# Order of 64-column and 32-column matmuls in the medium expert items of a mixture-of-experts layer

## The chip, the cores and the metric

The kernel runs on one core of a Trainium2 chip. The metric is the device time of one execution in microseconds (us); lower is better. One execution of the kernel before was also recorded by the hardware profiler, and all times below that carry a position are measured from the start of that execution's span.

## The reference

All arithmetic is float32. For 512 tokens of width 1024 the reference computes one encoder layer: a mixing block (spatial gating and forgetting attention), a mixture of experts, a gated addition and a final norm. The part that the change touches is the mixture of experts:

```
logits = xn @ w_router + b_router            # 512 tokens, 32 experts
top_v, top_i = top_k(logits, 4); gates = softmax(top_v)
for each expert e, on the tokens routed to it:
    h = x @ w_gu[e] + b_gu[e]                # 1024 -> 2048
    g, lin = split(h)                        # 1024 each
    g = min(g, 7); lin = clip(lin, -7, 7)
    act = g * sigmoid(1.702 * g) * (lin + 1)
    y = act @ w_dn[e] + b_dn[e]              # 1024 -> 1024
sum over a token's four experts of gate * y
```

Each expert has 8 MB of gate/up weights and 4 MB of down weights in float32. A block of work is an item: one expert with up to 128 of its tokens.

## The kernel before

The kernel is written by hand, engine by engine, with semaphores; each engine's program has its own loop over the items. What orders the work around the change is the order of instructions in TensorE's program, the waits in it, and the semaphores that it raises for the others.

**Item kinds.** Tokens are the columns of the stationary tile (up to 128), weights are streamed. `item(i, kind)` (line 901) has three forms. LARGE (97 to 128 tokens) uses full tiles. SMALL (up to 64 tokens) uses 64-column tiles: `halves` (line 884) splits the 1024 outputs of a part over two column tiles that work side by side, 512 outputs each. MEDIUM (65 to 96 tokens) does both: `halves` for the first 64 tokens (c = 0), and `quarters_of` (line 889) for the next 32 (c = 1), with four 32-column tiles of 256 outputs each. So a MEDIUM product is one `halves` piece of two matmuls of 512 columns and one `quarters_of` piece of four matmuls of 256 columns; each float32 matmul appears as two instructions in the trace.

**Gate/up.** For each of 8 K tiles (128 rows of w_gu, one 1 MB chunk of the ring), TensorE waits for the chunk and multiplies part 0 (gate) and part 1 (up), in MEDIUM each for c = 0 and c = 1, into banks 2c + part. After K tile 1 it makes the token list of item i + 2 (full-size matmuls of 2 columns) and adds the biases by a bf16 product with `esel`. On the last K tile each piece but the last raises `gu_done` by one, the last one raises `chunk_used`. Then the down biases start banks 6 and 7.

**Activation.** VectorE waits in this order: `gu_done` 1 and clamps gate c = 0 (line 1301), `gu_done` 2 and clamps gate c = 1, `gu_done` 3 and clamps up c = 0 (line 1307), adds one and multiplies (line 1309), multiplies by the sigmoid from ScalarE (line 1312); then the same three for c = 1 behind `chunk_used`. Ahead of the clamps of an item VectorE reads the places of its rows (line 1278), and for that waits until the previous item's scatters have landed.

**Down.** TensorE transposes the activation of c = 0 (line 935), then the rows of token data for item i + 2 (line 850), and runs the down products over 8 K tiles f (two per 1 MB chunk, chunks 8 to 11). In MEDIUM the pieces of c = 1 for f = 0 to 3 come behind those of c = 0, since the second transpose comes between f = 1 and f = 2; from f = 4 both alternate.

**Queues.** SyncE loads chunk c of the next item as soon as `chunk_used` says that this item is done with it; the ring holds 12 chunks, one item. ScalarE writes the scaled result after the last chunk, GpSimd then issues three indirect scatters with addition, and a gather for item i + 2.

Of the kernel before, what the change touches and what calls it, by code (L numbers as in the profile page):

```python
# [15 lines left out]
NT, KD = SEQ // P, D // P  # L16
# [12 lines left out]
LARGE, MEDIUM, SMALL = 0, 1, 2  # L29


def build(nc, x, p, g_mix, w_in, ln_g, ln_b, w_s, b_s, b_f, g_a, g_b, w_out, g_moe, w_router,
# [23 lines left out]
    with ctx:  # L56
# [3 lines left out]
        def sem(name):  # L60
            return ctx.enter_context(nc.semaphore(name))
# [108 lines left out]
        def bank(b, n=1):  # L170
            return PS[:, b * BANK:(b + n) * BANK]
# [59 lines left out]
        S = {n: sem(n) for n in names}  # L231
        x_in = [sem(f"x_in{j}") for j in range(NT)]
        blk_in = {n: sem(f"blk_{n}") for n in ("u", "va", "v", "q", "k", "oa", "ob")}
        arrived = [sem(f"arrived{c}") for c in range(NCHUNK)]
# [395 lines left out]
        def _(pe):  # L630
            def mm(dst, lhsT, rhs, start, stop, shared=False):
                return pe.matmul(dst, lhsT, rhs, start=start, stop=stop, skip_group_check=shared)  # L632
# [17 lines left out]
            for g in range(NG):  # L650
                last = pe.transpose(bank(2)[:, g * P:(g + 1) * P], ws_nat[:, g, :], ident[:, :])
# [52 lines left out]
            for j in range(NT):  # L704
                for i in range(j + 1):
                    last = mm(c_ps[:, j, :], tri if i == j else ones, logf[:, i, :], i == 0, i == j)
# [93 lines left out]
            for k in range(2):  # L800
                for j in range(NT):
                    last = pe.transpose(bank(6 + k)[:, j * P:(j + 1) * P], pnat[:, j, k * P:(k + 1) * P], ident[:, :])
# [31 lines left out]
            for j in range(NT):  # L834
                last = mm(cnt_ps, ones, Mk[:, j, :], j == 0, j == NT - 1)
            last.then_inc(S["rank_done"], 1)

            def list_tokens(n):
                pe.wait_ge(S["sel_ready"], n)
                for j in range(NT):  # L840
                    last = mm(idx_ps, selm[:, j, :], dcur[:, j, :], j == 0, j == NT - 1)
                last.then_inc(S["idxmm_done"], 1)

            def transpose_rows(n, item_before=True):
                pe.wait_ge(S["gathered"], n * 16)
                pe.wait_ge(S["list_ready"], n)
                if item_before:
                    pe.wait_ge(S["cur_ready"], n - 1)
                for k in range(KD):
                    last = pe.transpose(T_ps[:, k, :], xg[:, k * P:(k + 1) * P], ident[:, :])  # L850
                last.then_inc(S["xtrans_done"], 1)
# [3 lines left out]
            for j in range(NT):  # L855
                last = mm(cntT_ps, Mk[:, j, :], ones[:, 0:1], j == 0, j == NT - 1)
# [11 lines left out]
            def gate_up(k, part, lo, n):  # L868
                return ring[:, k, part * F + lo:part * F + lo + n]

            def gu_bias(part, lo, n):
                return bias3[:, part * F + lo:part * F + lo + n]

            def down(f, lo, n):
                at = (f % 2) * D + lo
                return ring[:, 8 + f // 2, at:at + n]
# [17 lines left out]
            def product(kind, b, c, lhsT, rhs, start, stop):  # L894
                if kind == LARGE:
                    return mm(bank(b), lhsT, rhs(c * 512, 512), start, stop, True)
                if c == 0:
                    return halves(b, lhsT[:, 0:HALF], rhs, start, stop)
                return quarters_of(b, lhsT[:, HALF:HALF + QUARTER], rhs, start, stop)

            def item(i, kind):
                parts = range(1 if kind == SMALL else 2)
                pe.wait_ge(S["xt_ready"], i + 1)

                pe.wait_ge(S["list_ready"], i + 1)
                for n in range(2):
                    last = mm(dup_ps[:, n, :], ident[:, :] if kind == LARGE else dup[:, n, :], lcur, True, True)
                last.then_inc(S["dup_done"], 1)
                pe.wait_ge(S["at_ready"], i * 2 + 1)
                pe.wait_ge(S["act_ready"], i * 2 + 1)  # L910

                pieces = [(part, c) for part in range(2) for c in parts]
                for k in range(KD):
                    pe.wait_ge(arrived[k], (i + 1) * 16)
                    for n, (part, c) in enumerate(pieces):
                        last = product(kind, 2 * c + part, c, xTm[:, k, :],
                                       lambda lo, m: gate_up(k, part, lo, m), k == 0, k == KD - 1)
                        if k == KD - 1 and n < len(pieces) - 1:
                            last.then_inc(S["gu_done"], 2 if kind == SMALL else 1)
                    last.then_inc(S["chunk_used"], 1)  # L920
                    if k == 1:
                        list_tokens(i + 2)
                        pe.wait_ge(S["esel_ready"], i + 1)
                        for part, c in pieces:
                            product(kind, 2 * c + part, c, esel[:, :], lambda lo, m: gu_bias(part, lo, m), False, False)
                pe.wait_ge(S["ys_ready"], i + 1)
                for c in parts:
                    last = product(kind, 6 + c, c, esel[:, :], dn_bias, True, False)
                if kind == SMALL:
                    last.then_inc(S["gu_done"], 1)  # L930

                def transpose_activations(c):
                    pe.wait_ge(S["act_ready"], i * 2 + (c + 2))
                    for f in range(2 if kind == MEDIUM and c else 4):
                        last = pe.transpose(bank(c)[:, f * P:(f + 1) * P], ubuf[:, c, f * P:(f + 1) * P], ident[:, :])  # L935
                    last.then_inc(S["atrans_done"], 2 if kind == SMALL else 1)

                def down_product(f, c):
                    if kind == LARGE:
                        lhsT = aT[:, f, :]  # L940
                    elif c == 0:
                        lhsT = aT[:, f % 4, (f // 4) * HALF:(f // 4 + 1) * HALF]
                    else:
                        lhsT = aT[:, 4 + f % 2, (f // 2) * QUARTER:(f // 2 + 1) * QUARTER]
                    rhs = lambda lo, m: down(f, lo, m)
                    if kind == LARGE:
                        return mm(bank(6 + c), lhsT, rhs(c * 512, 512), False, f == KD - 1, True)
                    return (quarters_of if c else halves)(6 + c, lhsT, rhs, False, f == KD - 1)

                transpose_activations(0)  # L950
                transpose_rows(i + 2)

                behind = 4 if kind == MEDIUM else 0
                for f in range(KD):
                    if f % 2 == 0:
                        pe.wait_ge(arrived[8 + f // 2], (i + 1) * 16)
                    if f in (0, 4):
                        pe.wait_ge(S["at_ready"], i * 2 + (2 if kind == SMALL or f == 0 else 3))
                    if f == 2 and kind != SMALL:
                        transpose_activations(1)  # L960
                    if behind and f == behind:
                        for g in range(behind):
                            last = down_product(g, 1)
                            if g % 2:
                                last.then_inc(S["chunk_used"], 1)
                    for c in parts:
                        if c == 0 or f >= behind:
                            last = down_product(f, c)
                    if f % 2 and f >= behind:
                        last.then_inc(S["chunk_used"], 1)  # L970

            pe.wait_ge(S["pw_evac"], 8)
            pe.wait_ge(S["bias_part"], 3)
            with pe.Fori(0, E) as i:
                kind = pe.value_load(kind_i[0:1, bass.ds(i, 1)], min_val=0, max_val=SMALL)
                with pe.If(kind > MEDIUM):
                    item(i, SMALL)
                with pe.Else():
                    with pe.If(kind > LARGE):
                        item(i, MEDIUM)  # L980
                    with pe.Else():
                        item(i, LARGE)
# [404 lines left out]
```

## Time and profile before

| | us |
|---|---|
| median of 3 runs | 1643.75 |
| lowest, highest | 1640.61, 1645.88 |
| span of the profiled execution | 1641.2 |
| TensorE matmuls busy | 1486.7 (91% of the span) |
| VectorE busy | 419.4 (26%) |
| ScalarE busy | 253.2 (15%) |
| TensorE's waits for the activation, 32 of them | 99.3 |

The page names no time of the profiled execution other than its span. Busy time of TensorE counts a matmul from its issue to a modelled end, so pauses of some tenths of a microsecond between matmuls stand inside it; the weight loads (PEld) have starts of their own, which show them. The loop over the 32 items takes the stretch from 355 to about 1561 us, the mixing block and routing stand ahead of it, and the gated addition and norm behind.

### The profile page before, as it was taken

How to read it: one execution, taken by the hardware profiler on the slowest of the kernel's cores; microseconds unless marked ns; L12 is line 12 of the kernel's file. 1: busy time of each engine (PE TensorE's matmuls, PEld its weight loads, DVE VectorE, ACT ScalarE, POOL GpSimd, SP SyncE). 2: the span in 40 equal slices, each digit the busy share in tenths (PEclk: the TensorE clock that was granted, in tenths of full speed). 3: DMA queues.
4: the chain of work that ended last, by engine and by line, in shares of the span. 5: the costliest groups of instructions: out<-in, count | busy, mean ns of one | idle time of the engine just before them, and what ended most of it. 6: DMA issues, size and time to landing. Idle time of an engine off the chain costs nothing.

```text
span 1641.2 us, 23173 instructions
## 1 busy us (share of the span) xinstructions
PE 1486.7 (91%) x8575; PEld 574.6 (35%) x8576; DVE 419.4 (26%) x1024; ACT 253.2 (15%) x416; POOL 231.6 (14%) x219
## 2 busy tenths in 40 slices
PE   6999999979899889988989988889889998988867
PEld 3455544433223223233232332332332232323333
DVE  2022534441212222132222222322222122122323
ACT  2112323201111111111011111111111111111111
POOL 1000102211111111111121021111211111111110
PEclk9999999979999999999999999999999999989989
DMA  9300311448988989889898899898998889898720
GB/s 323 111 1 12 120 52 43 158 159 292 385 300 310 397 316 380 301 333 392 335 376 321 302 386 398 328 393 333 378 405 323 304 298 383 313 363 319 300 74 39
DMA packets 106354, 453.51 MB, mean 276 GB/s; under 512 B 21568, under 2 KB 23500, under 8 KB 73464
## 3 DMA queue, kind: packets, MB, share of 16 engines
q1 hardware_dynamic: 84816, 431.94, 68.0%
q0 software_dynamic: 19008, 16.86, 4.6%
q10 hardware_dynamic: 2504, 4.36, 0.7%
q8 instruction: 16, 0.26, 0.1%
q14 instruction: 10, 0.08, 0.0%
HBM read 447.29 MB, written 27.92 MB: 290 GB/s over the span
## 4 chain that ended last, share of the span: by engine, by line
PE 60%; DMA 11%; DVE 6%; issue 5%; POOL 1%; ACT 1%; POOLq 0%; DVEq 0%; ACTq 0%; SPq 0%
PE PS L632 54%; DMA sums<-QK,scr 10%; PE PS L850 3%; PE PS L935 2%; DVE XT L1312 1%; DVE XT L1309 1%; POOL sums L426 1%; DVE XT L1307 1%; PE PS L639 1%; DVE XT L1301 1%; ACT QK L597 1%; DMA scr<-token_rows,scr 0%; DMA h<-sums 0%; DVE scr L1278 0%; POOL rstd L385 0%
## 5 line engine op out<-in xcount | busy, mean ns | idle before, releaser
L632 PE MATMUL PS<-ring,VV 128*32 128x256 f32 (+1 forms) x4096 | 634.3, 500 | 0.0
L632 PE MATMUL PS<-ring,XT 128*32 128x256 f32 (+2 forms) x2496 | 516.8, 523 | 0.0
L632 PEld LDWEIGHTS PS<-ring,VV 128*32 128x32 f32 (+1 forms) x4096 | 162.1, 122 | 436.1 <-issue 430.9
L632 PEld LDWEIGHTS PS<-ring,XT 128*32 128x32 f32 (+2 forms) x2496 | 174.3, 137 | 303.9 <-issue 295.0
L426 POOL DMA_INDIRECT sums<-QK,scr x66 | 103.5, 1568 | 982.1 <-ACT QK L597 934.6
L586 ACT ACTIVATE XT<-XT 128x512 f32<-128x512 f32 x64 | 39.3, 630 | 640.6 <-DVE XT L1301 640.6
L935 PE MATMUL PS<-ident,XT 128*128 128x128 f32 x160 | 33.8, 336 | 99.3 <-DVE XT L1312 99.3
L1268 DVE TENSOR_SCALAR scr<-PS 128x1 uint32<-128x1 f32 x33 | 5.2, 158 | 418.0 <-PE PS L632 418.0
L1301 DVE TENSOR_SCALAR XT<-PS 128x512 f32<-128x512 f32 x64 | 41.2, 686 | 174.5 <-PE PS L632 174.5
L1278 DVE COPY scr<-PS 128x2 f32<-128x2 f32 x32 | 5.1, 159 | 290.1 <-DMA sums<-QK,scr 290.0
L596 ACT ACTIVATE QK<-PS,scr 128x512 f32<-128x512 f32 x32 | 22.0, 687 | 289.0 <-PE PS L632 289.0
L935 PEld LDWEIGHTS PS<-ident,XT 128*128 128x128 f32 x160 | 20.3, 164 | 126.4 <-DVE XT L1312 113.4
L632 PE MATMUL PS<-XT,ring 128*128 128x512 f32 x128 | 58.8, 604 | 0.0
L589 ACT ACTIVATE XT<-PS 128x512 f32<-128x512 f32 x64 | 36.5, 597 | 120.4 <-PE PS L935 120.4
L430 POOL DMA_INDIRECT sums<-QK,scr x33 | 51.3, 1554 | 10.0 <-issue 10.0
L1099 DVE SCALAR_TENSOR_TENSOR scr<-PS,ctok,scr 128x128 f32<-128x128 f32 (+3 forms) x32 | 17.6, 550 | 136.2 <-PE PS L632 106.0
L850 PE MATMUL PS<-ident,scr 128*128 128x128 f32 x264 | 47.0, 337 | 0.4 <-DMA scr<-token_rows,scr 0.4
L632 PE MATMUL PS<-scr,esel 96*64 96x512 bf16 (+1 forms) x384 | 45.2, 339 | 0.0
L1307 DVE TENSOR_SCALAR XT<-PS 128x512 f32<-128x512 f32 x64 | 43.8, 684 | 4.6 <-PE PS L632 4.6
L1312 DVE TENSOR_TENSOR XT<-XT 128x512 f32<-128x512 f32 x64 | 44.3, 692 | 2.2
L1309 DVE SCALAR_TENSOR_TENSOR XT<-XT 128x512 f32<-128x512 f32 x64 | 44.3, 692 | 2.2
L416 POOL DMA_INDIRECT scr<-token_rows,scr x33 | 35.5, 1075 | 65.3 <-issue 33.9
(177 smaller groups left out, 876.0 us busy)
## 6 DMA issues: line engine op xcount, KB each, us to landing
ring<-in_w_gu SPq DMA_DIRECT2D x256, 1024.0 KB, 8.7
ring<-in_w_dn SPq DMA_DIRECT2D x128, 1024.0 KB, 7.1
ring<-in_w_in SPq DMA_DIRECT2D x5, 2048.0 KB, 16.5
ring<-in_w_out SPq DMA_DIRECT2D x2, 2048.0 KB, 14.5
ring<-in_w_ple_gate SPq DMA_DIRECT2D x1, 4096.0 KB, 13.9
h<-in_x SPq DMA_DIRECT2D x4, 512.0 KB, 5.0
token_rows<-XS ACTq DMA_DIRECT2D x4, 512.0 KB, 5.7
sums<-h ACTq DMA_DIRECT2D x1, 2048.0 KB, 19.3
```

The costliest lines, as they stand in the source:

```text
L416: pool.indirect_dma_start(xg, None, token_rows, bass.IndirectOffsetOnAxis(gidx, 0), bounds_check=bound, oob_is_err=False).then_inc(S["gath ...
L426: pool.indirect_dma_start(sums, bass.IndirectOffsetOnAxis(scur[:, c:c + 1], 0), ys[:, c, :], None, bounds_check=bound, oob_is_err=False, c ...
L430: pool.indirect_dma_start(sums_q, bass.IndirectOffsetOnAxis(scur[:, 2:3], 0), ys[:, 1, 0:D // 4], None, bounds_check=bound, oob_is_err=Fal ...
L586: act.activation(sbuf[:, c, :], gbuf[:, c, :], ACT.Sigmoid, scale=ALPHA).then_inc(S["sig_ready"], 1)
L589: act.activation(XT[:, 6 + c, :], bank(c), ACT.Copy).then_inc(S["at_ready"], 1)
L632: return pe.matmul(dst, lhsT, rhs, start=start, stop=stop, skip_group_check=shared)
L850: last = pe.transpose(T_ps[:, k, :], xg[:, k * P:(k + 1) * P], ident[:, :])
L935: last = pe.transpose(bank(c)[:, f * P:(f + 1) * P], ubuf[:, c, f * P:(f + 1) * P], ident[:, :])
L1301: ts(gbuf[:, c, :], bank(2 * c), LIMIT, None, ALU.min).then_inc(S["g_ready"], 1)
L1307: ts(ubuf[:, c, :], bank(2 * c + 1), LIMIT, -LIMIT, ALU.min, ALU.max).then_inc(S["u_ready"], 1)
L1309: stt(ubuf[:, c, :], ubuf[:, c, :], 1.0, gbuf[:, c, :], ALU.add, ALU.mult).then_inc(S["a_ready"], 1)
L1312: tt(ubuf[:, c, :], ubuf[:, c, :], sbuf[:, c, :], ALU.mult).then_inc(S["act_ready"], 1)
```

## The change

In MEDIUM items alone, the order of the pieces is another, and with it the places of three kinds of semaphore raises and waits. Gate/up: on even K tiles both parts of c = 1 come first and then both of c = 0, on odd ones c = 0 first. The last K tile is odd; there `gu_done` rises by one after (part 0, c = 0), by nothing after (part 1, c = 0), and by two after (part 0, c = 1). The biases follow the order of K tile 1. Down: the six groups of the new loop are c = 0 for f 0 to 3, c = 1 for f 0 to 3 and then 4 and 5, c = 0 for 4 to 7, c = 1 for 6 and 7. `chunk_used` rises when the later of the two pieces of a chunk is issued. No instruction is added or left out. SMALL and LARGE keep their order.

```diff
-                pieces = [(part, c) for part in range(2) for c in parts]
                 for k in range(KD):
                     pe.wait_ge(arrived[k], (i + 1) * 16)
+                    turned = kind == MEDIUM and k % 2 == 0
+                    pieces = [(part, c) for c in (reversed(parts) if turned else parts) for part in range(2)]
+                    if kind != MEDIUM:
+                        pieces = [(part, c) for part in range(2) for c in parts]
                     for n, (part, c) in enumerate(pieces):
                         last = product(kind, 2 * c + part, c, xTm[:, k, :],
                                        lambda lo, m: gate_up(k, part, lo, m), k == 0, k == KD - 1)
-                        if k == KD - 1 and n < len(pieces) - 1:
-                            last.then_inc(S["gu_done"], 2 if kind == SMALL else 1)
+                        if k == KD - 1 and n < len(pieces) - 1 and (kind != MEDIUM or c == n // 2 and part == 0):
+                            last.then_inc(S["gu_done"], 2 if kind == SMALL or n == 2 and kind == MEDIUM else 1)
...
-                for f in range(KD):
+                for f in range(KD) if kind != MEDIUM else ():
...
+                if kind == MEDIUM:
+                    for c, fs in ((0, (0, 1, 2, 3)), (1, (0, 1, 2, 3)), (1, (4, 5)), (0, (4, 5)), (0, (6, 7)), (1, (6, 7))):
+                        for f in fs:
+                            if f % 2 == 0 and (c, f) in ((0, 0), (0, 2), (1, 4), (0, 6)):
+                                pe.wait_ge(arrived[8 + f // 2], (i + 1) * 16)
+                            if (c, f) == (0, 0):
+                                pe.wait_ge(S["at_ready"], i * 2 + 2)
+                            if (c, f) == (0, 2):
+                                transpose_activations(1)
+                            if (c, f) == (1, 0):
+                                pe.wait_ge(S["at_ready"], i * 2 + 3)
+                            last = down_product(f, c)
+                            if f % 2 and (c == 1) == (f not in (4, 5)):
+                                last.then_inc(S["chunk_used"], 1)
```

## Rows read from the trace of the kernel before

**Rows 1.** The page's first line.

```profile
span 1641.2 us, 23173 instructions
```

**Rows 2.** TensorE's groups by shape: line, tensors, shapes, count | busy us, mean ns.

```profile
L632 PE MATMUL PS<-ring,VV 128*32 128x256 f32 x2048 | 164.0, 392 | 0.0
```

**Rows 3.** TensorE's waits: us in total, times, longest us.

```profile
PE PS L935 <- DVE XT L1312: 99.3, 32, 7.0
```

**Rows 4.** Timeline of TensorE, one medium item: start, length, instructions, idle before.

```profile
477.25 0.61 PE L632 MATMUL PS<-scr,dup 128*128 128x2 f32 x4
...
485.08 1.19 PE L632 MATMUL PS<-scr,esel 96*64 96x512 bf16 x12
486.20 19.01 PE L632 MATMUL PS<-ring,VV 128*64 128x512 f32 x144
505.14 0.63 PE L632 MATMUL PS<-scr,esel 96*64 96x512 bf16 x6
506.89 0.66 PE L935 MATMUL PS<-ident,XT 128*128 128x128 f32 x4 [1.12 <-DVE XT L1312]
...
510.22 0.44 PE L935 MATMUL PS<-ident,XT 128*128 128x128 f32 x2
...
520.63 0.61 PE L632 MATMUL PS<-scr,dup 128*128 128x2 f32 x4
```

**Rows 5.** The same timeline, the small item behind it.

```profile
525.74 0.62 PE L632 MATMUL PS<-scr,esel 96*64 96x512 bf16 x4
526.19 10.47 PE L632 MATMUL PS<-ring,VV 128*64 128x512 f32 x48
536.49 0.39 PE L632 MATMUL PS<-scr,esel 96*64 96x512 bf16 x2
541.70 1.11 PE L935 MATMUL PS<-ident,XT 128*128 128x128 f32 x4 [4.82 <-DVE XT L1312]
...
551.50 0.61 PE L632 MATMUL PS<-scr,dup 128*128 128x2 f32 x4
```

**Rows 6.** Timeline of VectorE, reading the places, in both items.

```profile
492.27 0.16 DVE L1278 COPY scr<-PS 128x2 f32<-128x2 f32 x1 [6.86 <-DMA sums<-QK,scr]
...
537.75 0.16 DVE L1278 COPY scr<-PS 128x2 f32<-128x2 f32 x1 [11.68 <-DMA sums<-QK,scr]
```

**Rows 7.** Timeline of TensorE's weight loads, down stage of a medium item.

```profile
469.07 1.45 PEld L632 LDWEIGHTS PS<-ring,XT 128*32 128x32 f32 x32 [0.81 <-issue]
470.93 0.20 PEld L632 LDWEIGHTS PS<-ring,XT 128*64 128x64 f32 x4 [0.41 <-issue]
471.94 0.16 PEld L632 LDWEIGHTS PS<-ring,XT 128*32 128x32 f32 x8 [0.81 <-issue]
472.51 0.20 PEld L632 LDWEIGHTS PS<-ring,XT 128*64 128x64 f32 x4 [0.41 <-issue]
```

**Rows 8.** Timeline of VectorE, activation of the medium item of rows 4.

```profile
503.11 1.29 DVE L1301 TENSOR_SCALAR XT<-PS 128x512 f32<-128x512 f32 x2 [10.24 <-PE PS L632]
504.69 0.69 DVE L1307 TENSOR_SCALAR XT<-PS 128x512 f32<-128x512 f32 x1 [0.29 <-PE PS L632]
...
506.14 0.69 DVE L1312 TENSOR_TENSOR XT<-XT 128x512 f32<-128x512 f32 x1
...
508.20 0.69 DVE L1312 TENSOR_TENSOR XT<-XT 128x512 f32<-128x512 f32 x1
```

**Rows 9.** Loads into the ring from 400 to 1571 us, issue to landing.

```profile
DMA to landing us min/median/max: 4.7/7.8/16.5
```

**Rows 10.** Timeline of TensorE, the transposes in two other small items.

```profile
765.59 0.66 PE L935 MATMUL PS<-ident,XT 128*128 128x128 f32 x4 [4.10 <-DVE XT L1312]
...
1443.22 1.12 PE L935 MATMUL PS<-ident,XT 128*128 128x128 f32 x4 [7.00 <-DVE XT L1312]
```

**Rows 11.** Two stretches: busy us by engine, then granted clock, DMA share, GB/s.

```profile
433.90:461.00 27.10, 27.10 (x210) 7.40 (x208) 1.96 (x8) 3.10 (x4) 5.76 (x4) 1.00 0.98 365
...
1443.50:1447.80 4.30, 4.30 (x18) 2.74 (x19) 3.01 (x5) 1.09 (x2) 0.00 (x0) 0.50 1.01 423
```

## The prediction

> **What bounds the kernel now.** I read the page first, for the span: 1641.2 us [rows 1], against a median of 1643.75 us of the runs. The page gives no other time of the profiled execution, so 2.5 us lie around the span or between executions; the sum below is made in us of the span and subtracted from the median. The list of TensorE instructions by shape came second. It shows 2048 gate/up matmuls of the 32-column form [rows 2]. An item of 65 to 96 tokens issues 128 of them (8 K tiles, 2 parts, 4 column tiles, and each f32 matmul is two instructions in the trace), so 16 of the 32 items take this branch. The other 16 show only 64-column forms, so they hold at most 64 tokens, and no item is of the large kind. I call them medium and small items.
>
> The list of waits came third: TensorE has one wait that recurs, once an item, for the last VectorE operation of the activation (32 times, 99.3 us, longest 7.0) [rows 3]. The timeline of TensorE over one medium and one small item shows how that is spread. In the medium item (477.25 to 520.63, 43.38 us) TensorE is in work except for 1.12 us before the activation's transposes [rows 4]. In the small item after it the same wait is 4.82 us [rows 5]. There it is not TensorE that VectorE was late for: VectorE stood until the previous item's scatter into the sums had landed, 17.1 us after the item's start (520.63 to 537.75); in the medium item it has landed 15.0 us after the start (477.25 to 492.27), over ten us before VectorE's first clamp at 503.11 [rows 6, 8]. So medium items are bound by TensorE, small ones by scatter and activation chain. The change touches only medium items, where a us taken from TensorE is a us of the end, unless a wait comes in its place.
>
> **What one change of tile shape costs.** The timeline of weight loads shows the starts of the pieces. Call H a product in 64-column tiles (4 instructions) and Q one in 32-column tiles (8). In the down stage four Q stand in a row: 32 loads start at 469.07 and the next H starts at 470.93, so 1.86 us. One Q alone between two H takes 471.94 to 472.51, 0.57 us [rows 7]. Three further Q cost 1.29, or 0.43 each; so the lone Q is 0.43 of work and 0.14 of change to H. A lone H takes 470.93 to 471.94, 1.01 us [rows 7]. H in a row are seen in the small item: 48 instructions, 12 H, from 526.19 to 536.49, 10.30 us, 0.86 each [rows 5]. So a change from H to Q costs 0.15, from Q to H 0.14; I take 0.145. A check: HQHQ must last 2 x (0.86 + 0.43) + 4 x 0.145 = 3.16, and six K tiles from 486.20 to 505.14 take 18.94, 3.16 each [rows 4].
>
> **Gate/up, f32 products.** Before, each K tile is HQHQ. After, even tiles are QQHH and odd ones HHQQ, so one change is inside each tile and none between tiles. K tiles 0 and 1 (then full-size matmuls of the token list come): 7 changes become 2. K tiles 2 to 7: 23 become 6. That is 22 removed. The entries from and exits to full-size matmuls stay as many as they were.
>
> **Bias rows.** The bf16 bias products HQHQ after tile 1 take 485.08 to 486.20, 1.12 us, with the change into tile 2 [rows 4]. After, HHQQ is followed by a Q. Two bias H in a row take 525.74 to 526.19, 0.45 [rows 5]; two Q stream half of that, 0.22; the one change left is what remains per change in the 1.12: (1.12 - 0.67) / 4 = 0.11. So 0.78 after, 0.34 saved for 3 changes.
>
> **Down.** Before, HHHH QQQQ HQHQHQHQ: 1 + 1 + 7 = 9 changes. After, HHHH QQQQQQ HHHH QQ: 3. So 6 removed. The waits stand at the same places or later; the wait for the third down chunk moves from ahead of the first Q to ahead of the fifth, which can only help.
>
> TensorE's work per medium item falls by (22 + 6) x 0.145 + 0.34 = 4.40 us.
>
> **What comes back through VectorE.** On the last K tile VectorE was released by H(gate), Q(gate), H(up) in turn. Now the order is H(gate), H(up), Q(gate), Q(up), and both remaining releases come at Q(gate). So the clamp of the second gate half runs after the third piece, and the first up clamp behind it. The two gate clamps take 1.29 us for both with the second some 0.60 behind the first; the up clamp started at 504.69, the product at 506.14 ended at 506.83, and the transposes started at 506.89 [rows 4, 8]. This whole chain moves by the 0.60 of the gate clamp. A second term is smaller: the third piece was an H followed by a change, whose result is out during the drain: VectorE had it at 504.69, and the last piece, a lone Q of 0.57 ahead of the row at 505.14, started at 504.57 [rows 4, 7, 8]. Now a Q follows a Q, and its result comes out while the next Q is already 0.2 under way, so 0.15 later against the end. The last piece with its exit stays 0.57. Together +0.75: the wait of 1.12 becomes about 1.87 us. ScalarE's sigmoids come between and are not last: the first still has over 2 us before its product needs it. The second activation follows the first at its old distance: it ended at 508.89 and the transposes that need it started at 510.22 [rows 4, 8], 1.3 us of slack, unchanged since both sides shift together.
>
> **Other queues.** GpSimd's gather for the item after next is issued at the same place behind tile 1, so earlier. The bound of one item of lead on the weight chunks stays: SyncE's loads take 4.7 to 16.5 us from issue to landing [rows 9]; a chunk freed early in an item is used at the same place in the next, at least a small item's 30.9 us later (520.63 to 551.50) [rows 4, 5]. In the down stage the first two chunks are freed 5.6 us before the item's end in place of 6.3, the third 2.9 in place of 3.2. The item that follows finds a little more queued, which could hold up its scatter.
>
> **The sum.** 4.40 - 0.75 = 3.65 us per medium item, which then lasts 39.7 us; 16 x 3.65 = 58.4 us. 1643.75 - 58.4 = 1585.4; I take 1585. Small items enter with zero. Their cost is bounded from both sides: the timeline of the whole loop shows 11 small items behind a medium one, and the wait was 4.82 in one of those and 4.10 in one that follows a small item [rows 5, 10], 0.7 us apart with queues filled differently. So 11 x 0.7 = 8 us more or less. The size of a change carries +-0.01, or 28 x 16 x 0.01 = 4.5 us, and the 0.75 some +-0.3, 5 us.
>
> **Rivals.**
> First, the gaps belong to the matmuls and not to the change of shape: a fixed cost per piece, whatever stands before it. Then the reordering gains nothing, the 0.75 us of the later gate clamp remains alone, and the time is 1643.75 + 16 x 0.75 = 1656 us, slower. It decides if a Q behind a Q costs above 0.53 us in gate/up. For it: gate/up Q never stand in a row before, and two Q there go to two banks. Against it: 32 instructions in 1.86 and not 4 x 0.57 = 2.28 us [rows 7]. The Trainium skill, "TensorEngine Tiling (Array Packing)", section Instruction Overhead, says that each matmul has an overhead of about 60 cycles, and so warns against many small tiles; read as a cost that each of the Q's eight instructions pays in sequence, that gives this rival, with no gain from the order. The row of four Q disagrees with it. Chance 3%.
>
> Second, the clock. TensorE's wait grows from 1.12 to 1.87 us. After a wait of 4.82 the transposes took 1.11 in place of 0.66 us, and in the stretch behind the 7.0 us wait the granted clock was 0.50, the 1.2 GHz level [rows 4, 5, 10, 11]. A fall in medium items would cost 1.4 (the stretch from transposes to the first H twice as long) to 2.9 us each, 22 to 46 in all: 1608 to 1631. Against it: after a wait of 4.10 us the transposes still took 0.66 [rows 10]. Chance 4%.
>
> Third, the loads. Medium gate/up has its DMA engines at 0.98 with 365 GB/s, though parts of small items move 423 [rows 11]. With 39.7 us per item its 14 MB need 350 GB/s on average. If queues grow over runs of small items until a chunk lands after TensorE reaches it, or the scatter waits of small items grow by over a us each, half of the gain goes: about 1614. Against it: the longest landing of 16.5 us leaves over 10 us of the lead [rows 9]. Chance 7%. The edits fail to remove changes at all only if another order is issued, which the code excludes; I give no chance to that beyond the first rival.
>
> **How the numbers follow.** The forecast holds 86%. Its own spread, 8 + 4.5 + 5 taken together as about +-11, gives 1574 to 1597; to the upper side I reach to 1600 for the mild cases of the third rival. Faster by over 0.3% (5 us, about what a measurement of this kernel can tell from no change): 0.96; within: 0.01; slower: 0.03.
>
> **What would show it.** In the weight loads: runs of 32 Q loads in 1.86 us in gate/up as well, six K tiles in 6 x 2.58 + 7 x 0.145 = 16.5 us including the exit. On TensorE: the transposes' wait in medium items near 1.87, with the transposes at 0.66. A medium item of 39.7. Small items unchanged within 0.7 us. I would be wrong if Q runs in gate/up take 0.57 a piece, if half clock follows the 1.87 us wait, or if small items' scatter waits grow.

## The result, and the profile after

The changed kernel takes 1615.3 us in the median (1610.91 to 1615.84, 4 runs) beside 1644.68 us for the kernel before (1640.61 to 1645.88, 4 runs). The ratio is 0.983, with a 95% interval of 0.981 to 0.985. It is faster by 29 us, half of the 58 us of the forecast, and outside the forecast's range of 1574 to 1600. The profiled execution took 1614.98 us, and its span is 1613.2 us.

First, what came as forecast. The timeline of TensorE's weight loads in the changed kernel shows the runs of 32-column loads that gate/up did not have before:

```profile
484.00 1.45 PEld L632 LDWEIGHTS PS<-ring,VV 128*32 128x32 f32 x32 [0.81 <-issue]
485.87 0.20 PEld L632 LDWEIGHTS PS<-ring,VV 128*64 128x64 f32 x4 [0.41 <-issue]
...
489.45 1.45 PEld L632 LDWEIGHTS PS<-ring,VV 128*32 128x32 f32 x32 [0.81 <-issue]
```

Four Q take 484.00 to 485.87, 1.87 us, as in the down stage before (1.86) [rows 7], although they alternate between two banks. The timeline of TensorE over two medium items of the changed kernel (the second from 685.22 on; columns as in [rows 4]) shows the rest:

```profile
479.45 16.52 PE L632 MATMUL PS<-ring,VV 128*32 128x256 f32 x144
495.90 0.63 PE L632 MATMUL PS<-scr,esel 96*64 96x512 bf16 x6
498.40 0.66 PE L938 MATMUL PS<-ident,XT 128*128 128x128 f32 x4 [1.87 <-DVE XT L1330]
...
499.87 1.94 PE L632 MATMUL PS<-ring,XT 128*64 128x512 f32 x8
501.73 0.44 PE L938 MATMUL PS<-ident,XT 128*128 128x128 f32 x2
502.10 9.25 PE L632 MATMUL PS<-ring,XT 128*64 128x512 f32 x88
511.99 0.58 PE L632 MATMUL PS<-scr,dup 128*128 128x2 f32 x4 [0.64 <-issue]
...
685.22 1.12 PE L938 MATMUL PS<-ident,XT 128*128 128x128 f32 x4 [1.87 <-DVE XT L1330]
686.13 1.91 PE L850 MATMUL PS<-ident,scr 128*128 128x128 f32 x8
687.97 2.23 PE L632 MATMUL PS<-ring,XT 128*64 128x512 f32 x8
690.13 0.44 PE L938 MATMUL PS<-ident,XT 128*128 128x128 f32 x2
```

Six K tiles run from 479.45 to 495.90, 16.45 us (forecast 16.5; 18.94 before [rows 4]). The transposes wait 1.87 us, to the digit. VectorE's timeline says why: the second gate clamp now starts with the third piece and the up clamp behind it.

```profile
494.16 0.69 DVE L1319 TENSOR_SCALAR XT<-PS 128x512 f32<-128x512 f32 x1 [8.21 <-PE PS L632]
495.61 0.69 DVE L1319 TENSOR_SCALAR XT<-PS 128x512 f32<-128x512 f32 x1 [0.76 <-PE PS L632]
496.22 0.68 DVE L1325 TENSOR_SCALAR XT<-PS 128x512 f32<-128x512 f32 x1
```

Two things were not in the sum. One is in the last rows of TensorE's timeline. In the item that starts at 471.6 the transposes after the wait took 0.66 us and the stretch from 498.40 to 501.73 took 3.33. In the item that starts at 658.4 the same wait of 1.87 us stands ahead of transposes of 1.12 us, and 685.22 to 690.13 took 4.91. The granted clock of that stretch (columns as in [rows 11]) lies between its levels of 1.2 and 2.4 GHz:

```profile
682.50:689.00 6.50, 4.63 (x30) 3.07 (x24) 5.50 (x8) 1.23 (x2) 0.00 (x0) 0.74 0.72 291
```

The other is the idle time of 0.64 us ahead of the next item at 511.99, marked "issue": TensorE waited for nothing that the profile shows. In TensorE's list of waits it is a line of its own. The changed kernel's list:

```profile
PE PS L938 <- DVE XT L1330: 105.2, 32, 6.7
...
PE PS L632 <- issue: 16.1, 17, 4.0
```

and the same line in the list of the kernel before:

```profile
PE PS L632 <- issue: 3.1, 1, 3.1
```

16 new entries, one per medium item, 12.1 us without the longest one, which both kernels have ahead of the first item. They are 0.63 to 0.68 us where a small item follows and 0.89 to 0.94 where a medium one does (once, behind the first item, 0.94 ahead of a small one). The items' lengths, taken from the timeline (start of the first `dup` matmul to that of the next item, so that a pause counts to the item before it), close the account of the medium items. The 32 items are numbered from 0; items 1 to 30 are 15 medium and 15 small:

```
kernel                 medium sum   shortest  clock fell in   small sum
before                      650.7      43.38              0       478.9
changed                     624.0      40.39             10       476.4
```

The forecast of 39.7 us was for each medium item. Its shortest are 40.4, which is 39.7 with the pause; the ten in which the clock fell are 42.0 to 42.4. Among items ahead of a small one, so with the same pause, a fall made 1.64 us. 15 x 3.65 = 54.8 us were forecast for these items and 26.7 came. Of the missing 28.1, the 15 pauses are 11.2 and ten falls at 1.64 are 16.4.

The rest of the span's 28.0 us is small: the first item gained 3.1 and the small ones 2.5, while the loop began 1.8 us later and the stretch from the last item's start to the end took 2.5 us more.

### The profile page after: what moved, and what is told of

It is laid out like the page before. It is cut to its first block, busy times and chain, and to the rows that moved or that the text cites. A ratio compares the mean times of both kernels' runs of the same rounds, so it can differ in the third digit from the quotient of the medians.

```text
span 1613.2 us, 23157 instructions
## 1 busy us (share of the span) xinstructions
PE 1438.9 (89%) x8575; PEld 624.8 (39%) x8576; DVE 420.1 (26%) x1024; ACT 253.8 (16%) x416; POOL 231.5 (14%) x219
## 4 chain that ended last, share of the span: by engine, by line
PE 60%; DMA 11%; DVE 6%; issue 5%; POOL 1%; ACT 0%; DVEq 0%; POOLq 0%; ACTq 0%; SPq 0%
PE PS L632 54%; DMA sums<-QK,scr 11%; PE PS L850 3%; PE PS L938 2%; DVE XT L1327 1%; DVE XT L1330 1%; DVE XT L1325 1%; PE PS L639 1%; DVE XT L1319 1%; POOL sums L426 1%; ACT QK L597 0%; DMA scr<-token_rows,scr 0%; DMA h<-sums 0%; DVE scr L1296 0%; POOL rstd L385 0%
## 5 line engine op out<-in xcount | busy, mean ns | idle before, releaser
L632 PE MATMUL PS<-ring,VV 128*32 128x256 f32 (+1 forms) x4096 | 582.3, 491 | 0.0
L632 PEld LDWEIGHTS PS<-ring,VV 128*32 128x32 f32 (+1 forms) x4096 | 196.4, 123 | 349.7 <-issue 318.6
L632 PEld LDWEIGHTS PS<-ring,XT 128*32 128x32 f32 (+2 forms) x2496 | 187.1, 141 | 290.9 <-issue 274.0
L938 PE MATMUL PS<-ident,XT 128*128 128x128 f32 x160 | 35.9, 353 | 105.2 <-DVE XT L1330 105.2
L1319 DVE TENSOR_SCALAR XT<-PS 128x512 f32<-128x512 f32 x64 | 42.8, 689 | 135.4 <-PE PS L632 135.4
L850 PE MATMUL PS<-ident,scr 128*128 128x128 f32 x264 | 52.3, 364 | 0.5 <-DMA scr<-token_rows,scr 0.5
L850 PEld LDWEIGHTS PS<-ident,scr 128*128 128x128 f32 x264 | 45.6, 193 | 1.8 <-DMA scr<-token_rows,scr 1.8
L1302 DVE TENSOR_TENSOR VV<-PS,vecT 128x1024 f32<-128x1024 f32 x33 | 40.3, 1223 | 21.0 <-PE PS L850 20.9
L639 PE MATMUL PS<-ident,XS 128*128 128x128 f32 x128 | 23.7, 349 | 22.8 <-DVE XS L1037 22.8
## 6 DMA issues: line engine op xcount, KB each, us to landing
ring<-in_w_in SPq DMA_DIRECT2D x5, 2048.0 KB, 16.5
```

The costliest lines, as they stand in the source:

```text
L639: last = pe.transpose(PAIR[n % 2][:, k, :], XS[:, n % 2, k * P:(k + 1) * P], ident[:, :])
L1302: tt(xTm, T_ps, spread(vecT[:, V_MOE:V_MOE + KD], P), ALU.mult).then_inc(S["xt_ready"], 1)
L1319: ts(gbuf[:, c, :], bank(2 * c), LIMIT, None, ALU.min).then_inc(S["g_ready"], 1)
```

## The experiments

Three theories were tested. CLOCK says that the longer wait lets the clock fall; its rival NARROW says that the longer runs of 32-column matmuls do. SEQUENCER says that the pause comes from the short instructions at an item's end.

**last_tile_old.** The last K tile keeps the old order.

```diff
-                    if kind != MEDIUM:
+                    if kind != MEDIUM or k == KD - 1:
                         pieces = [(part, c) for part in range(2) for c in parts]
...
-                        if k == KD - 1 and n < len(pieces) - 1 and (kind != MEDIUM or c == n // 2 and part == 0):
-                            last.then_inc(S["gu_done"], 2 if kind == SMALL or n == 2 and kind == MEDIUM else 1)
+                        if k == KD - 1 and n < len(pieces) - 1:
+                            last.then_inc(S["gu_done"], 2 if kind == SMALL else 1)
```

> The changed kernel, but the last gate/up K tile of medium items keeps the old order HQHQ and the old three raises, so the transposes' wait should be 1.12 us again and not 1.87. Two more changes of shape per item (+0.29 us), the chain 0.75 us shorter: 0.46 us per medium item gained, 7 us. Theory CLOCK (the wait of 1.87 us is what lets the granted clock fall in 10 of the 16 medium items, about 1.75 us each): the falls vanish, another 17 us, so about 1591 us in all. Rival NARROW (the clock falls because of the long runs of 32-column matmuls in the down stage or gate/up, not because of the wait): the falls stay, about 1608 us.

Measured: 1590.2 us (1585.75 to 1595.1), ratio 0.968 (0.965 to 0.971); CLOCK gave 1591, NARROW 1608. The transposes of a medium item and the clock of the stretch around them:

```profile
494.09 0.66 PE L938 MATMUL PS<-ident,XT 128*128 128x128 f32 x4 [1.12 <-DVE XT L1330]
```

```profile
490.50:507.00 16.50, 15.38 (x136) 5.96 (x128) 7.62 (x15) 2.42 (x4) 0.00 (x0) 1.00 0.65 259
```

The wait is 1.12 us and the clock fell in none of the medium items of the profiled execution, while the runs of 32 Q instructions in gate/up and of 48 in the down stage are still there. NARROW falls. The medium items 1 to 30 sum to 600.7 us, 23.3 less than in the changed kernel.

**before_late_gate.** The kernel before, with only the wait made longer.

```diff
-                        if k == KD - 1 and n < len(pieces) - 1:
-                            last.then_inc(S["gu_done"], 2 if kind == SMALL else 1)
+                        if k == KD - 1 and n < len(pieces) - 1 and (kind != MEDIUM or n != 1):
+                            last.then_inc(S["gu_done"], 2 if kind == SMALL or n == 2 and kind == MEDIUM else 1)
```

> The kernel before, with its old order, but VectorE is told of the second gate half only with the third piece, so the second gate clamp runs 0.60 us later and the transposes' wait becomes about 1.72 us in medium items. Theory CLOCK: the granted clock falls in a good part of the medium items although no 32-column runs were made longer: 16 x 0.6 = 9.6 us plus 5 to 20 us, so 1660 to 1675 us. Rival NARROW: no falls, only the 9.6 us, 1654 us.

Measured: 1669.5 us (1666.1 to 1674.85), ratio 1.016 (1.014 to 1.019). The transposes of one of its medium items, and the clock of a stretch behind their wait:

```profile
509.99 1.11 PE L935 MATMUL PS<-ident,XT 128*128 128x128 f32 x4 [1.72 <-DVE XT L1312]
```

```profile
511.00:516.00 5.00, 5.00 (x23) 2.52 (x23) 3.39 (x9) 1.20 (x2) 0.00 (x0) 0.77 0.22 90
```

With no piece moved, a wait of 1.72 us and transposes of 1.11: the clock fell in 9 of the 15 medium items 1 to 30, in none of them before. These 15 items sum to 23.6 us more: 9.0 for the wait itself and the rest for nine falls, 1.64 each (45.62 against 43.98 us an item). So lengthening the wait is enough, and the run above shows that with the wait back at 1.12 us the falls are gone: CLOCK is shown from both sides. The run also splits the 0.75 us of the prediction: 0.60 by the later gate clamp gives 1.72, and the other 0.15 to 1.87 comes with the changed order.

**down_old.** The changed kernel's gate/up with the old loop over the down stage (`for f in range(KD):` for all kinds, and the new loop left out).

> The changed kernel with the old down order (HHHH QQQQ HQHQHQHQ), gate/up changed. Theory SEQUENCER (two Q in a row at the end of an item are 16 short instructions, 0.86 us of work, behind which TensorE's queue runs dry while the loop's branch and register loads pass, 0.7 to 1.0 us a medium item): the dry time goes and 0.87 us of changes of shape comes back, so about equal, 1612 to 1617 us. If the dry time were tied to something else it would stay and the time be 1629. NARROW in its form with the down runs expects the clock falls to go as well: 1598 us; CLOCK expects them to stay.

Measured: 1620.2 us (1616.67 to 1625.03), ratio 0.986 (0.983 to 0.988); 3 us above the range that I expected. The next item's first matmul follows the last piece at once (TensorE's timeline):

```profile
511.74 3.56 PE L632 MATMUL PS<-ring,XT 128*32 128x256 f32 x28
515.22 0.61 PE L632 MATMUL PS<-scr,dup 128*128 128x2 f32 x4
```

The pause is gone from all medium items; in TensorE's list of waits "issue" is one entry again:

```profile
PE PS L632 <- issue: 4.0, 1, 4.0
```
 The undisturbed medium item lasts 40.58 us, which is 39.7 and the 0.87 of the old down order. The excess lies elsewhere: the clock fell in 12 medium items and not 10, which makes 3.3 us, and the small items 1 to 30 took 3.3 us more than in the changed kernel.

**end_wide.** Items end with 64-column pieces.

```diff
-                    for c, fs in ((0, (0, 1, 2, 3)), (1, (0, 1, 2, 3)), (1, (4, 5)), (0, (4, 5)), (0, (6, 7)), (1, (6, 7))):
+                    for c, fs in ((0, (0, 1, 2, 3)), (1, (0, 1, 2, 3, 4, 5, 6, 7)), (0, (4, 5, 6, 7))):
...
-                            if f % 2 and (c == 1) == (f not in (4, 5)):
+                            if f % 2 and (c == 1) == (f < 4):
```

(and the wait for the last down chunk stands ahead of the Q of f = 6).

> The changed kernel with the down order HHHH QQQQQQQQ HHHH: two changes of shape in place of three, and the item ends with 64-column pieces. SEQUENCER: the next item's first matmul follows the last piece without a pause, 0.7 to 1.0 us less per medium item plus 0.15: 14 to 18 us faster than the changed kernel, about 1600 us. Without that theory: 2 us faster, 1613. CLOCK expects the falls behind the 1.87 us wait to stay in either case.

Measured: 1607.7 us (1603.66 to 1608.89), ratio 0.977 (0.975 to 0.979). TensorE's timeline of a small item between its neighbours, and its wait list:

```profile
502.56 9.11 PE L632 MATMUL PS<-ring,XT 128*64 128x512 f32 x88
511.60 0.61 PE L632 MATMUL PS<-scr,dup 128*128 128x2 f32 x4
...
532.93 1.11 PE L938 MATMUL PS<-ident,XT 128*128 128x128 f32 x4 [5.09 <-DVE XT L1330]
```

```profile
PE PS L938 <- DVE XT L1330: 114.5, 32, 6.7
```

The pause is gone, medium items without a fall last 39.58 us, and the clock fell in 8 of them. The medium items 1 to 30 gained 17.2 us, 3.3 of it from two falls fewer. But only half of the expected 14 to 18 us came in the whole: the small items 1 to 30 sum to 487.6 us, 11 more than in the changed kernel. Their wait for the activation grew: all 32 waits make 114.5 us against 105.2, with 1.87 in every medium item of both kernels. The place is the one that [rows 6] showed: a small item's transposes wait for the previous item's scatters, which ScalarE and GpSimd start from the end of that item's products, not from the loop's top. Where TensorE pauses at the top, a following small item begins later and waits shorter, so that part of the pause is given back. How much, three kernels tell. The 11 small items that follow a medium one sum to 351.9 us in the changed kernel, to 355.8 and 356.4 in the kernel before and down_old, which have no pause either, and to 362.1 in end_wide. So the pause gives back about 0.4 us in each of these items, 4 to 5 us in all. The other 6 of end_wide's 10 us in them belong to something else in its order, which no run separates.

SEQUENCER is shown as to the place: the three kernels whose medium items end in two Q (the changed one, last_tile_old, act_early) pause at the end of every medium item, and none of the others does.

As to how: the trace has the sequencer's own branches and register loads. In the kernel before, the branch at a medium item's end is reached with 16 matmuls still to start, 2.11 us ahead of the next item's first matmul (475.14 to 477.25). In the changed kernel 12 are left, all of 32 columns, with 1.05 us of work, and the way through branch, load of the item's kind and the waits to the first matmul takes 1.68 to 1.99 us; what is left of it over the work is the pause of 0.63 to 0.94. In end_wide 14 wide ones are left and the branch comes 3.56 us ahead. Counted in matmuls these leads differ little (12 to 16), in time by a factor of three, since short ones cover less time.

**act_early.** The changed kernel, in which VectorE finishes c = 0 before it begins c = 1; ScalarE likewise (its two loops over c become one). Both releases for c = 0 come by the second piece.

```diff
                 for c in range(2):
-                    dve.wait_ge(S["gu_done"], i * 3 + (c + 1))
+                    dve.wait_ge(*((S["gu_done"], i * 3 + 1) if c == 0 else (S["chunk_used"], i * NCHUNK + 8)))
                     ts(gbuf[:, c, :], bank(2 * c), LIMIT, None, ALU.min).then_inc(S["g_ready"], 1)
-                for c in range(2):
                     if c == 0:
                         dve.wait_ge(S["gu_done"], i * 3 + 3)
-                    else:
-                        dve.wait_ge(S["chunk_used"], i * NCHUNK + 8)
...
-                        if k == KD - 1 and n < len(pieces) - 1 and (kind != MEDIUM or c == n // 2 and part == 0):
-                            last.then_inc(S["gu_done"], 2 if kind == SMALL or n == 2 and kind == MEDIUM else 1)
+                        if k == KD - 1 and n < len(pieces) - 1 and (kind != MEDIUM or c == 0):
+                            last.then_inc(S["gu_done"], 2 if kind == SMALL or n == 1 and kind == MEDIUM else 1)
```

> The changed kernel with VectorE finishing the activation of c = 0 (clamp gate, clamp up, add-multiply, multiply) before it clamps the gate of c = 1, ScalarE in the same order (sigmoid, copy of the transposes, then again), and in medium items all release for c = 0 given with the second piece, H(up). The 0.60 us of the second gate clamp leave the chain and the chain starts a Q earlier, so the transposes' wait in medium items should be about 0.65 us in place of 1.87, and in small items 0.6 us less than before. CLOCK: no falls in medium items; 16 x 1.2 = 19, 17 for the falls, 16 x 0.6 = 10 in small items: about 1570 us. If the falls had stayed: 1587. A step that may fail: ScalarE's copy of the first transposes against its second sigmoid.

Measured: 1568.2 us (1559.83 to 1571.81) beside 1646.9 of the kernel before on the same chip, ratio 0.952 (0.949 to 0.954). TensorE's timeline of a medium item:

```profile
490.55 0.63 PE L631 MATMUL PS<-scr,esel 96*64 96x512 bf16 x6
491.86 0.66 PE L937 MATMUL PS<-ident,XT 128*128 128x128 f32 x4 [0.69 <-DVE XT L1326]
...
505.49 0.58 PE L631 MATMUL PS<-scr,dup 128*128 128x2 f32 x4 [0.68 <-issue]
```

The wait is 0.69 us, the clock fell in no medium item, and these sum to 590.0 us, 34 less than in the changed kernel. The new piece order is what allows this: both pieces of c = 0 are out before those of c = 1.

**before_act_early.** The same edit of VectorE and ScalarE on the kernel before.

> The kernel before with the same order of VectorE and ScalarE and nothing of the change. In its medium items the up clamp started with the third piece and not behind the second gate clamp, so nothing is gained there (wait 1.12 still); small items lose the 0.60 us of the second gate clamp from their wait: 16 x 0.6 to 0.8 = 10 to 13 us, about 1633 us. With the run of act_early it tells how much of that one comes from medium items alone.

Measured: 1635.2 us (1634.76 to 1637.22), ratio 0.992 (0.989 to 0.995). Its medium items last 43.38 us as before. So of the 79 us between the kernel before and act_early some 12 by the medians belong to the VectorE order by itself (in the profiled executions the small items 1 to 30 sum to 6.2 us less, where 10 to 13 were expected), 29 to the new order of pieces by itself, and the rest to the two together.

**early_and_wide.** act_early with the down order of end_wide.

> act_early together with the down order of end_wide (HHHH QQQQQQQQ HHHH). SEQUENCER: the pause of 0.7 us at the loop's top is paid where a medium item follows and is hidden by the scatter's wait where a small one follows, as end_wide showed (small items 0.7 us longer there), so again 7 to 8 us less: about 1562 us.

Measured: 1564.6 us (1558.86 to 1570.02), ratio 0.950 (0.947 to 0.954). Medium items 1 to 30 sum to 575.9 us, 14 less than in act_early; small items to 469.2, 7 more. The profiled spans are 1557.1 and 1558.1 us and the intervals of the two ratios overlap, so a gain over act_early is not settled.

**places_later.** early_and_wide, in which the read of the places, with its wait for the scatters, moves behind the activation of c = 0. The wait for `cur_ready` and the call of `take_offsets`, not shown below, move along.

```diff
-                dve.wait_ge(S["ys_ready"], i + 1)
-                dve.wait_ge(S["scattered_a"], (i + 1) * 16)
...
                     tt(ubuf[:, c, :], ubuf[:, c, :], sbuf[:, c, :], ALU.mult).then_inc(S["act_ready"], 1)
+                    if c == 0:
+                        dve.wait_ge(S["ys_ready"], i + 1)
+                        dve.wait_ge(S["scattered_a"], (i + 1) * 16)
...
+                        take_places(i)
```

> early_and_wide, and VectorE reads the places of the rows, with its wait for the previous item's scatters, behind the activation of c = 0 and not ahead of the clamps. In small items the transposes then wait for their own activation, about 1 to 1.5 us, and the token rows' transposes behind them wait until the scatters have landed at 17 to 18 us from the item's start, so the stand of some 5 us splits into two, 2.5 to 3 us in all. If the granted clock stays up in small items (it fell in nearly all, 2.2 us each): 16 x (2.5 + 2.2) = 75 us less, about 1487 us. If the loads set the pace of small items instead (their DMA share is 1.00), the gain is smaller: with 12.6 MB at 410 GB/s an item can't fall below 30.7 us for long, then 16 x 1 = 16 us at most, about 1546 us.

Measured: 1548.8 us (1542.5 to 1561.85), ratio 0.942 (0.937 to 0.948), the fastest version and 66 us below the changed kernel's median. Of the two expectations the larger gain (1487) missed and the smaller (1546) was near. Its wait list and one small item:

```profile
PE PS L937 <- DVE XT L1318: 46.8, 32, 2.2
PE PS L849 <- DMA scr<-token_rows,scr: 24.2, 12, 3.8
```

```profile
522.76 0.66 PE L937 MATMUL PS<-ident,XT 128*128 128x128 f32 x4 [2.25 <-DVE XT L1318]
525.57 1.97 PE L849 MATMUL PS<-ident,scr 128*128 128x128 f32 x8 [2.16 <-DMA scr<-token_rows,scr]
527.47 8.89 PE L631 MATMUL PS<-ring,XT 128*64 128x512 f32 x32
```

The transposes wait no more than 2.25 us, but in 12 items the token rows' transposes then wait for the gather of those rows, 24.2 us in all, and the eight transposes behind that second wait take 1.97 us in place of 1.04. Small items behind a small one last 27.0 to 28.5 us, those behind a medium one 29.4 to 33.1. Whether the gather is late for its place in GpSimd's queue or for the weight loads beside it was not tried.

## Why the prediction was wrong, point by point

- **Cost of a change of shape** (0.145 us, 28 of them, and 0.34 us at the bias rows): right. Gate/up and down of an undisturbed item have the lengths of the sum, the bias rows 0.78 us as worked out (478.67 to 479.45 in the changed kernel's timeline), and the first rival, a cost per matmul whatever stands before it, is excluded by the runs of 1.87 us in gate/up. The Trainium skill, "TensorEngine Tiling (Array Packing)", section Instruction Overhead, says that each matmul has an overhead of about 60 cycles. Read as a cost that column tiles pay in sequence, that is this rival; the trace disagrees with this reading, with 32 instructions of 32-column tiles in 1.87 us.
- **The wait behind VectorE** (1.87 us): right in its size, and in both of its terms, 0.60 and 0.15, as before_late_gate separates them. What failed is the step after it, the price of a wait. I gave the fall of the clock 4%, on the ground that a small item's transposes had followed a wait of 4.10 us at 0.66 us [rows 10]. I stopped reading one row too early. The next row of that timeline, of the kernel before:

```profile
766.08 1.58 PE L850 MATMUL PS<-ident,scr 128*128 128x128 f32 x8
```

These eight transposes take 1.04 us at full clock; the clock fell there too, half a us later. Of the 16 small items of the kernel before it stayed up only in the last, behind 2.37 us:

```profile
1548.92 0.66 PE L935 MATMUL PS<-ident,XT 128*128 128x128 f32 x4 [2.37 <-DVE XT L1312]
```

So among the loop's waits above 1.12 us the trace had one row for the forecast and 15 against it. But the 15 are of 4.10 to 7.00 us and the one for it is the nearest to 1.87, so these rows could say that a fall had a real chance, not how large. In the changed kernel the clock fell in the last small item too, behind the same wait:

```profile
1518.39 1.11 PE L938 MATMUL PS<-ident,XT 128*128 128x128 f32 x4 [2.37 <-DVE XT L1330]
```

As a term: 10 falls at 1.64 us, 16.4 us, put at nothing in the sum. The second rival's price, 1.4 to 2.9 us an item, holds; its chance was the error, and that the clock may fall in some of the items was not among the cases.
- **The item's end**: the term is missing. I counted the entries and exits of the list and bias products, and of the down order only the changes of shape. That the item now ends in two Q, and what TensorE's sequencer does in that time, was not in the working. It measured 12.1 us of pauses, of which the small items behind gave 4 to 5 back.
- **Small items enter with zero, 8 us more or less**: right in the size, 2.5 us less. It is the sum of two effects: in down_old, which has no pause, they take 0.8 us more than in the kernel before.
- **Loads** (third rival): excluded as the cause. last_tile_old empties the ring faster than the changed kernel and reached its forecast, and TensorE's list of waits has no entry for the ring in any of these kernels.

## What to carry to other kernels

An order that saves work on the bounding engine can lengthen the wait behind it. Price that wait not only by its length but by what the clock does after waits of that length, over all such rows of the trace and not one. Where the trace has no row of that length, as here between 1.12 and 2.37 us, both outcomes belong in the range. And move the work that the wait is for (here the activation of the half that is ready) forward with the order.
End a loop's body with long instructions, since the sequencer's lead covered 1.05 us with short ones and 3.56 with long ones, where the loop's top took up to 1.99; but look at what the next iteration's first wait is for before you count the pause as a cost.

## What the runs showed of the hardware

- TensorE's granted clock fell in 8 to 12 of 15 equal medium items after a wait of 1.71 to 1.88 us (end_wide 8, before_late_gate 9, the changed kernel 10, down_old 12), and in none after 1.12 us (the kernel before, last_tile_old, before_act_early) or 0.69 us (act_early, early_and_wide, places_later). A fall cost 1.64 us. These are items 1 to 30 of one profiled execution of each kernel. Two other executions of last_tile_old took 1594 and 1595 us at a mean granted clock of 0.950 and 0.951, against 1586 us at 0.955 in the profiled one, so a fall in those is not excluded.
- The wait's length alone does not decide it. Behind 2.37 us the clock stayed up in the kernel before and fell in the changed one, and in a small item of act_early (start 717.0) it stayed up behind 3.22 us. Why it falls in one item and not in its equal neighbour is open; no run separates it.
- The fall can come behind the first instructions after a wait: at 765.59 four transposes still ran at full clock (0.66 us), and the eight at 766.08 took 1.58 us in place of 1.04.
- A change between 64-column and 32-column tiles costs 0.14 to 0.15 us with f32 products of 128 rows, in either direction, and about 0.11 us with the bf16 bias products.
- TensorE's sequencer was 12 to 16 matmuls ahead of the array at a medium item's end, which is 3.56 us with 14 wide ones (end_wide) and 1.05 us of work with 12 of 32 columns (the changed kernel), and the way over the loop's top took 1.68 to 1.99 us there.
